# A bias table read slanted from DRAM, and later steps for sample states, in a hybrid decoder layer

**Trace summary.** How to read it: one execution, slowest core, us unless ns; L and a number is a source line. 1 busy time by engine, 2 the same in 40 slices (tenths; PEclk the granted TensorE clock), 3 DMA queues, 4 the chain that set the end, 5 groups by cost and what they waited for, 6 DMA issues and landing times. The chain is left out here.

```text
span 1315.2 us, 23304 instructions
## 1 busy us (share of the span) xinstructions
PE 1219.5 (93%) x9759; PEld 1148.6 (87%) x9759; DVE 606.5 (46%) x972; ACT 466.7 (35%) x756; POOL 100.3 (8%) x180
## 2 busy tenths in 40 slices
PE   5899998879988999999989889998999999999997
PEld 4779997769987899899888679996999999999997
DVE  3522224553531343436537546646656655643332
ACT  3273333443341444245235244423333333322222
POOL 0000011100001000120131012000000000000000
PEclk8889998899988999999989879998999999999999
DMA  9645466544216321451444458661687888346671
GB/s 298 190 157 161 154 198 237 183 138 133 69 56 226 114 92 47 137 179 33 142 149 157 140 203 286 204 186 33 193 277 258 276 274 283 90 149 230 216 243 69
DMA packets 164225, 225.53 MB, mean 171 GB/s; under 512 B 7172, under 2 KB 147838, under 8 KB 162716
## 3 DMA queue, kind: packets, MB, share of 16 engines
q1 hardware_dynamic: 148864, 125.85, 31.3%
q10 hardware_dynamic: 1684, 54.56, 11.4%
q0 software_dynamic: 13600, 44.01, 9.9%
HBM read 200.81 MB, written 78.10 MB: 212 GB/s over the span
## 5 line engine op out<-in xcount | busy, mean ns | idle before, releaser
L376 PE MATMUL ps<-actH,whi 128*128 128x260 f32 x2064 | 442.2, 296 | 11.5 <-DVE actL L623 4.0
L376 PE MATMUL ps<-actL,whi 128*128 128x260 f32 x2064 | 421.7, 286 | 0.0
L376 PE MATMUL ps<-actH,wlo 128*128 128x260 f32 x2064 | 421.6, 286 | 0.0
L376 PEld LDWEIGHTS ps<-actH,whi 128*128 128x128 f32 x2064 | 325.6, 193 | 34.2 <-issue 28.8
L376 PEld LDWEIGHTS ps<-actL,whi 128*128 128x128 f32 x2064 | 325.3, 193 | 0.0
L376 PEld LDWEIGHTS ps<-actH,wlo 128*128 128x128 f32 x2064 | 324.8, 192 | 0.0
L360 DVE TENSOR_TENSOR wlo<-wraw,whi 128x2048 fp32r<-128x2048 f32 (+2 forms) x95 | 141.2, 1498 | 203.2 <-ACT whi L347 202.7
L347 ACT ACTIVATE whi<-wraw 128x2048 fp32r<-128x2048 f32 (+2 forms) x95 | 119.4, 1275 | 123.5 <-PE ps L376 94.3
L429 ACT ACTIVATE arena<-ps 128x520 f32<-128x520 f32 x74 | 44.5, 601 | 233.3 <-PE ps L376 233.2
L376 PE MATMUL ps<-gH,whi 128*128 128x260 f32 x352 | 71.7, 285 | 0.0
L376 PE MATMUL ps<-gL,whi 128*128 128x260 f32 x352 | 71.4, 284 | 0.0
(11 more groups left out here) (336 smaller groups left out, 1427.7 us busy)
## 6 DMA issues: line engine op xcount, KB each, us to landing
wraw<-in_w_in SPq DMA_DIRECT2D x38, 1024.0 KB, 5.3
out_win_s<-in_cache_win ACTq DMA_DIRECT2D x16, 2046.0 KB
wraw<-in_w_up SPq DMA_DIRECT2D x44, 512.0 KB, 5.9
out_win_s<-in_cache_win ACTq DMA_DIRECT2D x8, 2044.0 KB
arena<-in_w_ada SPq DMA_DIRECT2D x12, 1024.0 KB, 12.2
wraw<-in_w_ada SPq DMA_DIRECT2D x12, 1024.0 KB, 5.3
raw_gates<-arena SPq DMA_DIRECT2D x24, 260.0 KB, 5.1
arena<-raw_gates POOLq DMA_DIRECT2D x24, 260.0 KB, 4.8
```

The lines of the kernel that those rows point to most:

```text
L376: last = pe.matmul(ps[:, 2 * (n % 2) + a, 0:HT], wt, X[:, k0 + j, a * HT:a * HT + HT], start=begin and j == 0 and wt is hi and X is H, sto ...
```

**Timings so far.**

| | before |
|---|---|
| time, median of 3 | 1313.89 us |
| the profiled execution | 1316.87 us |
| its span | 1315.2 us |
| TensorE busy | 1219.5 us (93%) |
| VectorE busy | 606.5 us (46%) |
| ScalarE busy | 466.7 us (35%) |
| granted TensorE clock, mean | 0.96 |
| DMA | 225.53 MB |

**Task.**

```python
def _gla(q, k, v, logg, s0):          # the sample tokens start from a stored state s0, one per head
    def step(S, inp):
        ...
        o = (masked a) @ v + (qc * exp(b)) @ S
        S = S * exp(blast)[..., None] + einsum('bjhd,bjhv->bhdv', kd, vc)
        return S, o

def _dilated_prompt(q, k, v, rel_bias_g, window, dil):
    i = np.arange(ATT_BLOCK)[:, None]           # 128 queries of a block
    j = np.arange(2 * ATT_BLOCK)[None, :]       # keys of the block before and of its own
    off = ATT_BLOCK + i - j
    bucket = _t5_bucket(np.clip(off, 0, span) * dil)
    bias = jnp.transpose(rel_bias_g[bucket], (2, 0, 1))      # depends on i - j alone
    s = jnp.einsum('brnihe,brnjhe->brnhij', qb, kk) * (E ** -0.5) + bias[None, None, None]
    s = jnp.where(mask, s, -jnp.inf)
    ...
```

**Change tried.** The table by distance and the sample bias are made in the phase before GLA and stored to DRAM. GpSimd then writes each row of the table 128 times, and in `att0` reads it with a stride of one row less one column for each partition, so that it arrives turned. The flips, their copies and their steps are dropped. GLA's output is stored after each head by GpSimd; the samples' columns follow at the end. The sample states move to other steps, and their values have five buffers in place of three.

```diff
+        sd = dram("sample_bias", NS * AH, NG * SK)
+        rd = dram("bias_rows", NG * AH, P, BW)
...
-                if x.get("phase") == "gla" and x["kind"] in ("ak0", "av0") and m == 0:
-                    half = 2 * (x["kind"] == "av0") + x["m0"] % 4 // 2
-                    act.wait_ge(s(f"stored{half}"), 32)
-                    act.wait_ge(s("gs_read"), half + 5)
+                if x["kind"] == "aq0" and m == 0:
+                    act.wait_ge(s("gs_new"), 1 + x["m0"] // 2)
+                if x["kind"] in ("ak0", "av0") and m == 0:
+                    slot = 2 * (x["kind"] == "av0") + x["m0"] % 4 // 2
+                    act.wait_ge(s(f"stored{slot}"), 32)
+                    act.wait_ge(s("gs_read"), slot + 5)
...
-        VA, VB, VC = (at(c, GH * GDV) for c in (17616, 16576, 15536))
-        vwide = [VA, VB, VC, VA, VB, VA, VB, VA]
-        V_FREE = [0, 0, 0, 1, 2, 4, 5, 6]
-        O_FREE = [0, 3, 7, 8]
-        S_STEP = [3, 6, 8, 10, 13, 15, 17, 20]
-        S_FIRST, S_LAST = (0, 1, 4, 7), (0, 3, 6, 7)
+        V0, V1, V2, V3, V4 = (at(c, GH * GDV) for c in (4160, 5200, 15536, 16576, 17616))
+        vwide = [V0, V1, V2, V3, V4, V3, V4, V4]
+        V_FREE = [0, 0, 0, 0, 0, 4, 5, 7]
+        O_FREE = [0, 3, 6, 8]
+        S_STEP, R_STEP = [6, 10, 12, 13, 17, 19, 20, 24], [7, 11, 14, 14, 18, 21, 21, 25]
+        S_FIRST, S_LAST = (0, 2, 5), (None, 1, 4, 7)
...
             def read_out(step):
-                if step - 1 in S_STEP:
-                    b = S_STEP.index(step - 1)
+                for b in range(NS):
+                    if R_STEP[b] != step:
+                        continue
                     pe.wait_ge(s("gs_new"), b + 1)
...
+                def spill_out(h):
+                    pool.wait_ge(s("o_done"), h + 1)
+                    pool.dma_start(od3[:, 2 * h:2 * h + 2, 0:TP], oT2[:, 2 * h:2 * h + 2, 0:TP]).then_inc(s("o_spilled"), 16)
...
                 load_values(1)
+                pool.wait_ge(s("bias_spilled"), 32)
+                for lo, hi, n in ((0, AH, BW), (AH, NG * AH, 2 * P)):
+                    pool.dma_start(rd[lo:hi, :, 0:n], bd[lo:hi, 0:n].unsqueeze(1).to_broadcast([hi - lo, P, n]))\
+                        .then_inc(s("bias_spilled"), 16)
+                store_prompt(0)
                 load_state(2)
                 load_values(2)
+                store_state(0)
+                spill_out(0)
...
-        def bias_sp(sp):
...
+        def bias_pool(pool):
+            pool.wait_ge(s("bias_spilled"), 64)
+            pool.wait_ge(s("o_spilled"), 16 * (GH + 1))
             for g in range(NG):
                 lo, hi = BC[g]
-                src = bass.AP(bd.tensor, g * AH * BW, [[1, P], [BW, AH], [1, hi - lo]])
-                sp.dma_start(hank[:, :, lo:hi], src).then_inc(s("hank_in"), 16)
...
+                src = bass.AP(rd.tensor, g * AH * P * BW + P - 1, [[BW - 1, P], [P * BW, AH], [1, hi - lo]])
+                pool.dma_start(biasT[:, :, lo:hi], src).then_inc(s("bias_in"), 16)
+            pool.dma_start(sbias.rearrange("p g n -> p (g n)"), sd).then_inc(s("bias_in"), 16)
...
-        def flip_pe(pe, h):
...
-            pe.matmul(ps[:, 4 + h % 2, :], flip, hank[:, h, :], start=True, stop=True).then_inc(s("flipped"), 1)
...
-                    stream_sp(sp, us[:1])
-                    if g == 0:
-                        sp.wait_ge(s("o_all"), 1)
-                        sp.dma_start(od, oT2.rearrange("p k t -> p (k t)")).then_inc(s("o_spilled"), 16)
-                    stream_sp(sp, us[1:])
+                    stream_sp(sp, us)
```

More of the change, by code:

```diff
@@ L853, in program @@
         Sring = [at(6240 + 1040 * d, GH * GDV) for d in range(SD)]
-        VA, VB, VC = (at(c, GH * GDV) for c in (17616, 16576, 15536))
-        vwide = [VA, VB, VC, VA, VB, VA, VB, VA]
-        V_FREE = [0, 0, 0, 1, 2, 4, 5, 6]
-        O_FREE = [0, 3, 7, 8]
-        S_STEP = [3, 6, 8, 10, 13, 15, 17, 20]
-        S_FIRST, S_LAST = (0, 1, 4, 7), (0, 3, 6, 7)
+        V0, V1, V2, V3, V4 = (at(c, GH * GDV) for c in (4160, 5200, 15536, 16576, 17616))
[3 more added lines that the diff above has]
+        S_STEP, R_STEP = [6, 10, 12, 13, 17, 19, 20, 24], [7, 11, 14, 14, 18, 21, 21, 25]
+        relb = at(25540, NG * AH, parts=33)
+        relbS = at(25564, NG + 1, NS * AH, parts=33)
+        onehot = at(23872, NG * (BW + SK) + SK, parts=33)
+        bvec = at(25820, NG, BW, parts=AH)
+        sbiasW = at(26972, NG, SK, parts=NS * AH)
+        S_FIRST, S_LAST = (0, 2, 5), (None, 1, 4, 7)
         qS = at(27360, GH, NS * QC)
@@ L892, in v_pe @@
             if m == 0:
-                pe.wait_ge(s("g_ready"), 5)
+                pe.wait_ge(s("bvec_ready"), NG)
+                pe.wait_ge(s("sbias"), 1)
             if m >= 2:
@@ L921, in gla_in_pe @@
                     last.then_inc(s("z_ready"), 1)
+                elif 6 <= p < 6 + NG:
+                    g = p - 6
+                    if g == 0:
+                        pe.wait_ge(s("g_ready"), 5)
+                        pe.wait_ge(s("relb_ready"), 1)
+                    if g >= 2:
+                        pe.wait_ge(s("bvec_ready"), g - 1)
+                    pe.matmul(ps[0:AH, 4 + p % 2, 0:BW], relb[:, AH * g:AH * g + AH], onehot[:, BW * g:BW * g + BW],
+                              start=True, stop=True).then_inc(s("bvec_T"), 1)
+                elif p == 6 + NG:
+                    pe.wait_ge(s("bvec_ready"), 2)
+                    for g in range(NG):
+                        for i in range(g, NG + 1 if g == NG - 1 else g + 1):
+                            last = pe.matmul(ps[0:NS * AH, 5, SK * g:SK * g + SK], relbS[:, i, :],
+                                             onehot[:, NG * BW + SK * i:NG * BW + SK * i + SK], start=i == g,
+                                             stop=i == (NG if g == NG - 1 else g))
+                    last.then_inc(s("sbias_T"), 1)
                 elif p >= V_LAG and p % 2 == V_LAG % 2:
@@ L951, in gla_in_dve @@
                     dve.scalar_tensor_tensor(gS, ps[:, 4, 0:32], 0.0, rsS, ALU.min, ALU.subtract).then_inc(s("g_ready"), 1)
+                elif p == 5:
+                    dve.memset(relbS[:, NG - 1:NG + 1, :], 0.0)
+                    dch.link(dve, dve.memset(relb[32:33, :], 1.0))
+                    dve.wait_ge(s("late_in"), E2)
+                    for i in range(NG + 1):
+                        g, b0, n = (i, 0, NS) if i < NG - 1 else (NG - 1, i - (NG - 1), NS // 2)
+                        last = dve.tensor_copy(relbS[:, i, :].rearrange("p (b h) -> p b h", h=AH)[:, b0:NS:NS // n, :],
+                                               relb[:, AH * g:AH * g + AH].unsqueeze(1).to_broadcast([33, n, AH]))
+                    last.then_inc(s("relb_ready"), 1)
+                elif 6 <= p < 6 + NG:
+                    dve.wait_ge(s("bvec_T"), p - 5)
+                    dve.tensor_copy(bvec[:, p - 6, :], ps[0:AH, 4 + p % 2, 0:BW]).then_inc(s("bvec_ready"), 1)
+                elif p == 6 + NG:
+                    dve.wait_ge(s("sbias_T"), 1)
+                    dve.tensor_copy(sbiasW.rearrange("p g n -> p (g n)"), ps[0:NS * AH, 5, 0:NG * SK]).then_inc(s("sbias"), 1)
                 yield
@@ L997, in gla_pe @@
                 pe.wait_ge(s("kd_tok"), h + 1)
-                pe.wait_ge(s("aT"), 2 * h + 2)
+                pe.wait_ge(s("aT"), 2 * h + 1)
                 for c in range(NCH):
@@ L1118, in gla_dve @@
                 if h == 0:
+                    dve.wait_ge(s("bias_spilled"), 32)
                     dve.wait_ge(s("v_spilled"), 16)
@@ L1127, in gla_dve @@
                                   gmask.unsqueeze(1).to_broadcast([P, 4, P]), ALU.mult).then_inc(s("aT"), 1)
-                dve.wait_ge(s("gs_read"), S_LAST[h] + 1)
-                if h == 0:
+                if h >= 1:
+                    dve.wait_ge(s("gs_read"), S_LAST[h] + 1)
+                if h == 1:
                     dve.tensor_copy(oA, ps[:, 7, 0:GDV]).then_inc(s("aT"), 1)
-                else:
+                elif h >= 2:
                     dve.tensor_tensor(oA, oA, ps[:, 7, 0:GDV], ALU.add).then_inc(s("aT"), 1)
@@ L1186, in _ @@
                 pool.dma_start(wg2[GR:GR + 1, :], w["gla_bg"].rearrange("(a n) -> a n", a=1)).then_inc(s("late_in"), 16)
+                pool.wait_ge(s("z_ready"), 1)
+                pool.dma_start(relb[0:32, :], w["rel_bias"]).then_inc(s("late_in"), 16)
+                pool.dma_start(onehot, con["onehot"]).then_inc(s("late_in"), 16)
+                pool.wait_ge(s("bvec_ready"), NG)
+                pool.dma_start(bd.rearrange("(g h) n -> h g n", g=NG), bvec).then_inc(s("bias_spilled"), 16)
+                pool.wait_ge(s("sbias"), 1)
+                pool.dma_start(sd, sbiasW.rearrange("p g n -> p (g n)")).then_inc(s("bias_spilled"), 16)
                 pool.wait_ge(s("kvs"), 1)
@@ L1206, in store_state @@
                                    Sring[b % SD].rearrange("p (h v) -> p h v", h=GH)).then_inc(s(f"stored{b % SD}"), 16)
```

(45 more changed lines are left out.)

**Outcome.** Change in run time: -2.8%.

The changed kernel took 1276.31 us (median, 1273.38 to 1281.81) against 1313.88 us: a ratio of 0.972, with a 95% interval of 0.968 to 0.976. The profiled execution of after has a span of 1271.7 us, 43.5 us less than that of before; the medians differ by 37.6 us, so the two traces overstate the gain by some 6 us.

A forecast was written before the change was run, and what follows sets the result against it. TensorE was taken as the bound, so its waits, slow clock and vanished products count: 18.1 + 6 + 9.1 + 5.0 + 2 - 2 = 38 us, giving 1276 us, between 1262 and 1292.

The forecast's parts named there:

- The flips: Start of attention: 9.1 us of products vanish, with a 5.0 us wait and about 2 us of clock.
- late weights or a late bias: A loss of 2 us counted against the gain, for weights or the sample bias landing after TensorE needs them.
- The step that failed: GLA: four waits for new sample states, 18.1 us, put down to a queue where loads stand behind stores; nearly all go.
- supply: GLA: states and values share one queue with loads behind stores; later states and five value buffers remove nearly all 18.1 us.
- GLA's term: GLA: 18.1 us of waits for new sample states, plus 6 us for the lower clock in all the waits.
- slow clock: GLA: lower granted clock around the waits, at most 3.4 us per stretch with two waits, 6 us counted for all.
- the wait for the table: Start of attention: TensorE's 5.0 us wait for the table by distance goes.
- The copies: Table rows written to DRAM, 3.67 MB: 12 to 17 us of all DMA engines, with slack of several steps.
- the second step that failed: The matmuls that make the table by distance were said to only move, with no cost counted.
- the move of the table: The matmuls that make the table by distance, taken out of the start of attention, only move; no cost counted.
- only move: Claim that the matmuls making the table by distance change place, with neither gain nor loss counted.
- The wait of 3.4 us for the normed sample output: TensorE's wait at line 1027, forecast to stay at 3.4 us.

**Why the prediction was right on the time, and wrong on two steps.**

**The time.** Forecast were 1276 us; 1276.31 us were measured. So close a hit is luck: the four executions of the changed kernel lie between 1273.38 and 1281.81 us, and errors of the sum cancelled. By the stages of the two traces GLA gave 22.4 us where 24.1 us were forecast, attention 22.0 us where 16.1 us were, the phase of the gates lost 5.5 us where nothing was counted, and a loss of 2 us to late weights or a late bias did not come. Together that is a gain of 38.9 us against 38 us.

**The main causes.** Two of about equal weight. First, TensorE no longer waits in GLA for new sample states that VectorE makes too late: with the states' steps, buffers and loads changed alone the kernel took 1293.04 us, 20 us less than before, and the rest of the change, the bias table and the GLA store, took off 17 us more. Second, the relative bias costs TensorE neither the flips, the products with a flipped identity that turned the bias table, nor a wait: with the flips put back into the changed kernel it took 11.7 us more, and with the GLA output stored in one piece, so that the table is read later, 13.2 us more and TensorE waited 8.2 us for the bias.

**The step that failed: why TensorE waited in GLA.** The prediction put the waits of 18.1 us down to supply, a queue in which loads stand behind stores, and named later steps and five value buffers in place of three as the cure, without telling them apart. Five buffers and earlier loads of values alone changed nothing: 1311.48 us, the waits 18.4 us. Reading two states out one step later, with every transfer where it was, took away 11.2 us of the waits and 11 us of the time. For these two the order of the work was the cause: their values had been scaled 8 and 10 us before, but the states were made on VectorE behind the chain that opens a head, and TensorE's read-out stood before that chain could end. The changed steps put none there. That GLA's term came out near was luck as far as this reason goes: the same edit held the later steps, which were the cure. The Trainium skill ("TensorE: Matmul & The Clock Gate", the table at its head) says that VectorE's queue is strictly first in, first out; the trace agrees, as the longest-awaited state, its values scaled by 283.71 us, started only at 293.61 us, behind the chain's last instruction, begun at 293.00 us. Supply had a part in one wait of the four: ScalarE stood 5.06 us for state 0's values, the split of the next weights came late by that, and the new state behind it; TensorE waited 5.3 us.

**The size of GLA's term.** Forecast were 18.1 us of waits and 6 us of slow clock, 24.1 us. GLA took 22.4 us less in the trace: 15.6 us of waits, as one of 2.5 us stayed, and 6.8 us of clock, as the same products kept TensorE busy for 174.9 us at a mean granted clock of 0.95 before and for 168.0 us at 1.00 after. In the 5 us before 295 us in the trace of before TensorE did no product and the granted clock was 0.70; in the 5 us behind, with products again, it was 0.62, between the levels of 1.2 and 2.4 GHz. After the change it was 1.00 throughout GLA. The Trainium skill ("TensorE: Matmul & The Clock Gate", Part 1, "What's actually happening") says that a gate sets the share of clock pulses it lets through by how busy TensorE has lately been; the fall behind these waits agrees.

**The flips.** Forecast were 9.1 us of products, 5.0 us of waiting and 2 us of clock, 16.1 us. Attention took 22.0 us less. TensorE was busy 15.4 us less: 9.1 us are the flips, 3.9 us the products that make the table (2.4 and 1.5 us), which went to the gates, and the 2.4 us left go with a mean granted clock of 0.99 in place of 0.97. It waited 6.6 us less, 5.0 us of which is the wait for the table. Without the products that only moved, 18.1 us stand against the forecast's 16.1 us. Putting the flips two steps later in the kernel before gave 1312.00 us and could not price the wait by itself. The flips cost more than their products: put back they brought 8.0 us of products and 3.7 us more of waits for ScalarE.

**The copies, and the second step that failed, the move of the table.** The prediction counted 12 to 17 us of all DMA engines for the 128 copies of each row, and 2 us for late weights or a late bias. The queue's packets took 18.6 us of 16 engines more than before (11.7% of 1271.7 us against 9.9% of 1315.2 us), the GLA store, which moved to this queue, included. The copies landed 18.6 and 26.3 us after issue, in competition with sample loads and weights, and cost TensorE nothing: GLA took 176.1 us with them and 176.2 us without. But the prediction also had the products that make the table "only move", at no price, and that was wrong. The first of them waits 3.3 us behind the gates' chain, and gates and values took 117.4 us instead of 111.9 us (109.2 to 111.4 us in the traces of four other kernels that leave this stretch as before). Of that loss 3.9 us are the moved products, which attention got back; the wait is new.

**What stayed.** The wait of 3.4 us for the normed sample output is 3.4 us after, as forecast.

**What to carry to other kernels.**

When TensorE waits for a small piece of work on another engine, look at what that engine does just before it: if what it needs landed long before, as here, another step is the cure, not another buffer. Layout work can be moved to idle DMA time if it is ready early: 3.67 MB of copies were free here, but a read that starts 15 us later cost 13 us. A chain that is moved to another phase brings its own wait along; count what its first product will find there.

**What was not expected of the hardware.**

The DMA engines were busy for a share of 0.99 over 20 us, at 337 GB/s, and the weight stream did not slow TensorE at all: it was busy 18.95 us, as without the copies. Writing 2,048 KB from DRAM to DRAM in rows of 1 KB, read from the same 16 rows of the table, took up to 26.3 us to land behind 1,536 KB of the same kind, while reading 2,048 KB back to SBUF in three pieces with a stride between the rows landed in 7.7 to 9.0 us. How much of the difference is the repeated reading, how much the way from DRAM to DRAM and how much the competition was not tried.
